# An encoder layer on eight cores: split order of the input weights, banks of the query transposes, the modulation's bias, and unread matmuls at the start

### Which function is being tuned?

```python
mod = jax.nn.silu(c) @ w_ada + b_ada
sh1, sc1, g1, sh2, sc2, g2 = [m[:, None, :] for m in jnp.split(mod, 6, axis=-1)]

u = _layer_norm(x) * (1 + sc1) + sh1
h = u @ w_in
offs = [int(o) for o in np.cumsum(IN_SPLITS)[:-1]]
q_a, k_a, v_a, q_lat, kv_lat, k_rope = jnp.split(h, offs, axis=-1)
...
o_a = _block_attention(q_a, k_a, v_a, GQA_HEAD_DIM ** -0.5)
...
o_m = _block_attention(q_m, k_m, v_m, (MLA_NOPE_DIM + MLA_ROPE_DIM) ** -0.5)
mix = jnp.concatenate([_rms_norm(o_a, grp_norm_a), _rms_norm(o_m, grp_norm_b)], axis=-1) @ w_out
x = _layer_norm(alpha * x + g1 * mix, ln1_g, ln1_b)
u2 = _layer_norm(x) * (1 + sc2) + sh2
f = (jax.nn.silu(u2 @ w_gate) * (u2 @ w_up)) @ w_down
return _layer_norm(alpha * x + g2 * f, ln2_g, ln2_b)
```

### What was edited?

1. `split_in` and `in_lo` make only the two key/value parts of a tile; the query part of tile j is split after the key/value parts of tile j + 1 (`split_q`, `q_w_lo`, with semaphores of its own). TensorE multiplies all three token tiles with the key/value parts at once, and the queries two tiles later as before; the blocks of group 1 come one tile later.
2. Eleven matmuls (`keep_turning`) whose results nobody reads stand in TensorE's queue: 4 before block 3, 1 between block 3 and the transposes of group 0, 6 behind those.
3. The bias of groups 0 and 1 is loaded once, as columns of 8 KB in all, and added in `mod_cols` instead of `mod_rows`; two loads of bias rows of 256 KB go.
4. Transposes of the queries, and of the keys from tile 7, use five banks (0, 1, 4, 5, 6) in turn instead of three.
5. The loop over steps ends at 10. The last key tile's transposes and block 15 come after the scores of head 0, and the rest of group 2 (`mod_rows`, `mod_t`, `mod_cols`) in the attention's steps 1 to 4. A one-element exponential (`warm_table`) is put at step 10.

```diff
-    LAST = 12
+    LAST = 11
...
-    KT_STEP = {4: (0, 1)} | {s: (s - 3,) for s in range(5, 10)} | {10: (7, 8), 11: (9,)}
-    ADA_STEP = {6: (8,), 7: (9,), 8: (10,), 9: (11, 12), 10: (13, 14), 11: (15,)}
-    MOD_STEP = 11
-    BIAS_AT = (2, 6, 14, 22)
+    KT_STEP = {4: (0, 1)} | {s: (s - 3,) for s in range(5, 10)} | {10: (7, 8)}
+    ADA_STEP = {6: (8,), 7: (9,), 8: (10,), 9: (11, 12), 10: (13, 14)}
+    BIAS_AT = (14, 22)
...
+            def kv_first(s):
+
+                w = wkvp[0] if s < PSLOTS else [x[:, 0, :] for x in wkv]
+                out = KV_BANK(s)[:, 0:W_KV]
+                high = lambda: [pe.matmul(out, x[s % U_RING][:, 0, :], w[0][:, :], start=x is uh, stop=False) for x in (uh, ul)]
+                low = lambda: pe.matmul(out, uh[s % U_RING][:, 0, :], w[1][:, :], start=False, stop=False)
+                return high, low
...
-                unit(("kt", s), [tr(kd[r][:, g, :, :], g * P, P) for g in range(KVA)] + [tr(latf[r][:, :], 2 * P, P), tr(krd[r][:, :, :], 3 * P, P, rows_out=DM)], SMALL)
+                unit(("kt", s), [tr(kd[r][:, g, :, :], g * P, P) for g in range(KVA)] + [tr(latf[r][:, :], 2 * P, P), tr(krd[r][:, :, :], 3 * P, P, rows_out=DM)], SMALL if s < 7 else WIDE if s < SLOTS - 1 else (6,))
 
             SMALL = (4, 5, 6)
+            WIDE = (4, 0, 5, 1, 6)
...
+            def keep_turning(n):
+
+                for _ in range(n):
+                    pe.matmul(bank[3][:, :], uh[0][:, 0, :], uh[0][:, 0:4, :], start=True, stop=True)
+
             for s in range(3):
                 x_t(s)
                 ada(s)
+            for s in range(2):
+                for g in range(2):
+                    freed(pe, ("x", s, g))
+            keep_turning(4)
             ada(3)
+            keep_turning(1)
             mod_t(0, (6,))
+            keep_turning(6)
 
             for j in range(KT + Q_LAG):
                 if j < KT:
-                    pe.wait_ge(S["in_lo"], 3 * j + 1)
                     if j == 0:
                         for s in range(2):
                             for g in range(2):
                                 freed(pe, ("x", s, g))
-                    for s in range(2):
-                        kv(s, j)
-                    if j >= 4:
-                        ada(j)
+                        pe.wait_ge(S["in_hi"], 1)
+                        firsts = [kv_first(s) for s in range(2)]
+                        for high, _ in firsts:
+                            high()
+                        pe.wait_ge(S["in_lo"], 1)
+                        for _, low in firsts:
+                            low()
+                    else:
+                        pe.wait_ge(S["in_lo"], 2 * j + 1)
+                        for s in range(2):
+                            kv(s, j)
+                    if j == 0:
+                        for g in range(2):
+                            freed(pe, ("x", 2, g))
+                    pe.wait_ge(S["in_lo"], 2 * j + 2)
+                    kv(2, j)
+                if 5 <= j < KT + 1:
+                    ada(j - 1)
                 j -= Q_LAG
                 if j == 0:
                     freed(pe, ("mod", 0))
-                    for g in range(2):
-                        freed(pe, ("x", 2, g))
                 if j >= 0:
-                    pe.wait_ge(S["in_lo"], 3 * j + 3)
-                    kv(2, j)
+                    pe.wait_ge(S["wq_lo"], j + 1)
                     q_in(j)
...
-                        unit(("qn", g), [tr(head(SAMPLE, 4 * g + h), h * P, P, rows_out=NOPE) for h in range(4)], SMALL)
+                        unit(("qn", g), [tr(head(SAMPLE, 4 * g + h), h * P, P, rows_out=NOPE) for h in range(4)], WIDE)
-                        unit(("qr", g), [tr(qpe[:, HEADS * SAMPLE + 4 * g + h, :, :], h * P, P, rows_out=DM) for h in range(4)], SMALL)
+                        unit(("qr", g), [tr(qpe[:, HEADS * SAMPLE + 4 * g + h, :, :], h * P, P, rows_out=DM) for h in range(4)], WIDE)
-                        unit(("qb", g), [((0, P), h * P, (h + 1) * P, wuk_t[0:NOPE, 4 * g + h, :], nope_t[SAMPLE][0:NOPE, 4 * g + h, :]) for h in range(4)], SMALL)
+                        unit(("qb", g), [((0, P), h * P, (h + 1) * P, wuk_t[0:NOPE, 4 * g + h, :], nope_t[SAMPLE][0:NOPE, 4 * g + h, :]) for h in range(4)], WIDE)
-                if s == MOD_STEP:
-                    mod_t(2)
...
-            freed(pe, ("kt", SLOTS - 1))
+            pe.wait_ge(S["hkv_ready"], SLOTS)
             for g in range(3):
-                freed(pe, ("qb", g))
+                freed(pe, ("qa", g))
             for n in range(STEPS):
+                if n == 1:
+                    for g in range(3):
+                        freed(pe, ("qb", g))
+                if n == 2:
+                    freed(pe, ("kt", SLOTS - 1))
                 if n < NH:
                     if n >= 2:
                         pe.wait_ge(S["exped"], n - 1)
                     scores(n)
+                if n == 0:
+                    kt(SLOTS - 1)
+                    ada(2 * KT - 1)
+                if n == 3:
+                    mod_t(2)
...
+            act.dma_start(bias_cols[:, :, :], i["b_ada_columns"]).then_inc(S["bcols_in"], 16)
...
-                for out, c0, c1, seq in ((wkvp[j % Q_RING][0][:, :], W_Q, W_IN, PROMPT), (wkv[0][:, j, :], W_Q, W_IN, SAMPLE), (wq[j % Q_RING][0][:, :], 0, W_Q, SAMPLE)):
-                    act.activation(out, raw_in[j][:, c0:c1], ACT.Copy, scale=modt[:, seq, 1, j:j + 1]).then_inc(S["in_hi"], 1)
+                for out, seq in ((wkvp[j % Q_RING][0][:, :], PROMPT), (wkv[0][:, j, :], SAMPLE)):
+                    act.activation(out, raw_in[j][:, W_Q:W_IN], ACT.Copy, scale=modt[:, seq, 1, j:j + 1]).then_inc(S["in_hi"], 1)
+
+            def split_q(j):
+
+                act.activation(wq[j % Q_RING][0][:, :], raw_in[j][:, 0:W_Q], ACT.Copy, scale=modt[:, SAMPLE, 1, j:j + 1]).then_inc(S["wq_hi"], 1)
...
             for j in range(KT):
                 split_in(j)
+                if j >= 1:
+                    split_q(j - 1)
...
                 if s == 10:
+                    act.activation(warm[:, :], eps[:, 0:1], ACT.Exp)
                     q_hi("qb", qa_h, P)
...
-                dve.tensor_tensor(mrow[:, :], ADA_BANK[g], bias[:, :], ALU.add).then_inc(S["mod_sum"], 1)
+                ins = dve.tensor_tensor(mrow[:, :], ADA_BANK[g], bias[:, :], ALU.add) if g >= 2 else dve.tensor_copy(mrow[:, :], ADA_BANK[g])
+                ins.then_inc(S["mod_sum"], 1)
...
-                    ins = dve.tensor_scalar(out, src, 1.0, None, ALU.add) if v % 2 else dve.tensor_copy(out, src)
                     if g < 2:
-
-                        link(ins)
+                        link(dve.tensor_tensor(out, src, bias_cols[:, g, :].rearrange("p (q b) -> p q b", b=4), ALU.add))
                         ins = dve.tensor_tensor(out, out, cols[:, 2:4, :, s], ALU.add)
+                    else:
+                        ins = dve.tensor_scalar(out, src, 1.0, None, ALU.add) if v % 2 else dve.tensor_copy(out, src)
...
+            def q_w_lo(j):
+                dve.wait_ge(S["wq_hi"], j + 1)
+                hi, lo = wq[j % Q_RING]
+                dve.scalar_tensor_tensor(lo[:, :], raw_in[j][:, 0:W_Q], modt[:, SAMPLE, 1, j:j + 1], hi[:, :], ALU.mult, ALU.subtract).then_inc(S["wq_lo"], 1)
...
-                if s == MOD_STEP:
-                    mod_rows(2)
-                    mod_cols(2)
...
             for n in range(STEPS):
                 if n < NH:
                     largest(n)
+                if n == 0:
+                    keys_lo(SLOTS - 1)
+                if n == 1:
+                    mod_rows(2)
+                if n == 4:
+                    mod_cols(2)
```

More of the change, by code:

```diff
@@ L103, in encoder_layer @@
     bias, mrow = m("b_ada_rows", [P, 512]), m("mod_rows_sb", [P, 512])
+    bias_cols = m("b_ada_columns", [P, 2, KT])
     gain_qk, gain_lat = m("gain_qk", [P, 2, DA]), m("gain_lat", [P, RQ + RKV])
@@ L111, in encoder_layer @@
     lstats, lmv, lstd = m("ln_stats", [P, 1, 12]), m("ln_mean_var", [P, 1, 2]), m("ln_std", [P, 1, 1])
+    warm = m("warm_table", [P, 1])
     comb, qlast = m("combine", [P, P]), m("quarter_sums", [P, 2])
@@ L244, in encoder_layer @@
     names = """c_in consts_in sums_in tabs_in small_ready c_zero c_ready bias_in ada_used mod_sum mod_out g1_in g2_in
-    x_stat x_root x_hat u_hi u_lo in_hi in_lo kv_done q_pair q_zero q_evac q_part q_sum q_ready q_sq q_root q_rope q_lat q_square q_up q_up_out qm_rope
+    x_stat x_root x_hat u_hi u_lo in_hi in_lo wq_hi wq_lo bcols_in bcols_ready kv_done q_pair q_zero q_evac q_part q_sum q_ready q_sq q_root q_rope q_lat q_square q_up q_up_out qm_rope
     uq_in ukv_in hkv_ready v_hi_done k_root k_inv k_out kt_hi
@@ L535, in _ @@
                     for g in range(2):
-                        unit(("qn", g), [tr(head(SAMPLE, 4 * g + h), h * P, P, rows_out=NOPE) for h in range(4)], SMALL)
```

(53 more changed lines are left out.)

### Where does the old version spend its time?

The page is one execution under the profiler, slowest core; times in us unless marked ns, Lnnn a source line. Parts: engine busy times, 40 slices in busy tenths (PEclk is TensorE's granted clock), DMA queues, the critical chain, the costliest instruction groups (busy, mean ns, idle before and its releaser), DMA issues.

```text
span 423.5 us, 6269 instructions; the slowest of 8 cores (412.0 to 423.5 us)
## 1 busy us (share of the span) xinstructions
PE 368.9 (87%) x2199; PEld 261.0 (62%) x2199; DVE 291.6 (69%) x523; ACT 216.2 (51%) x453; POOL 59.6 (14%) x154
## 2 busy tenths in 40 slices
PE   0649999998998879999899897788699999999991
PEld 0317674897767555776689773664476567666661
DVE  2739914689848746678666648987687688686627
ACT  2427501795355345665666624446565675575520
POOL 0000000654997410000002020000000000000000
PEclk9968999999999877999999999989989999999998
DMA  6999961670223689963004699904948767778501
GB/s 194 333 316 339 327 230 50 170 253 2 99 101 111 213 275 216 331 241 106 2 1 94 218 254 266 364 36 147 364 141 296 245 219 282 286 214 299 192 2 62
DMA packets 21631, 83.55 MB, mean 197 GB/s; under 512 B 3288, under 2 KB 4056, under 8 KB 18528
## 3 DMA queue, kind: packets, MB, share of 16 engines
q1 hardware_dynamic: 20784, 81.76, 59.1%
q0 software_dynamic: 672, 1.33, 1.3%
q10 hardware_dynamic: 144, 0.07, 0.1%
HBM read 82.47 MB, written 0.67 MB: 196 GB/s over the span
## 4 chain that ended last, share of the span: by engine, by line
PE 59%; DVE 17%; DMA 13%; ACT 5%; issue 3%; SPq 2%; DVEq 0%; ACTq 0%
PE banks L349 11%; PE banks L350 10%; PE banks L351 10%; DMA w_ada<-in_w_ada 8%; PE banks L366 7%; DMA piece_raw<-in_w_gu 5%; PE banks L396 4%; PE banks L765 4%; DVE piece_lo L1472 3%; PE banks L652 2%; PE banks L369 2%; PE banks L568 1%; PE banks L418 1%; PE banks L410 1%; ACT piece_hi L1092 1%
## 5 line engine op out<-in xcount | busy, mean ns | idle before, releaser
L1472 DVE TENSOR_TENSOR piece_lo<-piece_raw,piece_hi 128x1024 fp32r<-128x1024 f32 x74 | 88.4, 1222 | 24.0 <-ACT piece_hi L1092 23.6
L1092 ACT ACTIVATE piece_hi<-piece_raw 128x1024 fp32r<-128x1024 f32 x74 | 75.5, 1054 | 18.4 <-DMA piece_raw<-in_w_gu 9.1
L349 PE MATMUL banks<-piece_hi,u_t_hi 128*128 128x512 f32 x88 | 37.7, 429 | 3.8 <-DVE u_t_lo L1595 2.0
L350 PE MATMUL banks<-piece_lo,u_t_hi 128*128 128x512 f32 x88 | 35.3, 401 | 0.0
L351 PE MATMUL banks<-piece_hi,u_t_lo 128*128 128x512 f32 x88 | 35.2, 400 | 0.0
L396 PE MATMUL banks<-w_ada,silu_c 128*32 128x512 f32 x192 | 27.9, 663 | 5.3 <-DMA w_ada<-in_w_ada 5.3
L1080 ACT ACTIVATE probs_t_hi<-banks 128x512 fp32r<-128x512 f32 (+1 forms) x36 | 19.2, 572 | 25.9 <-PE banks L366 25.9
L1432 DVE TENSOR_REDUCE neg_max<-banks 128x1 f32<-128x1024 f32 (+1 forms) x20 | 21.2, 1062 | 13.3 <-PE banks L351 6.7
L366 PE MATMUL banks<-ident,x_tile 128*128 128x128 f32 x80 | 12.2, 294 | 15.8 <-DVE x_tile L1243 13.5
L349 PEld LDWEIGHTS banks<-piece_hi,u_t_hi 128*128 128x128 f32 x88 | 17.1, 194 | 14.0 <-DVE hidden L1629 5.0
L956 ACT ACTIVATE x_hat_t_hi<-banks 128x512 fp32r<-128x512 f32 x20 | 11.0, 594 | 25.7 <-PE banks L366 25.7
(11 more groups left out here) (275 smaller groups left out, 857.9 us busy)
## 6 DMA issues: line engine op xcount, KB each, us to landing
w_ada<-in_w_ada SPq DMA_DIRECT2D x24, 1024.0 KB, 7.6
piece_raw<-in_w_gu SPq DMA_DIRECT2D x44, 512.0 KB, 7.8
piece_raw<-in_w_down SPq DMA_DIRECT2D x22, 512.0 KB, 5.9
x_tile<-in_x SPq DMA_DIRECT2D x10, 512.0 KB, 6.9
w_in_raw<-in_w_in SPq DMA_DIRECT2D x8, 592.0 KB, 20.2
piece_raw<-in_w_out SPq DMA_DIRECT2D x8, 512.0 KB, 9.7
b_ada_rows<-in_b_ada SPq DMA_DIRECT2D x4, 256.0 KB, 10.9
gate<-mod_rows POOLq DMA_DIRECT2D x2, 512.0 KB, 9.0
```

The source lines that it names most:

```text
L349: pe.matmul(out, a[0], b[0], start=start, stop=False)
L350: pe.matmul(out, a[0], b[1], start=False, stop=False)
L1092: act.activation(ring[n % RING][1][:, :], raws[n % RAWS][:, :], ACT.Copy).then_inc(S["w_hi"], 1)
L1472: dve.tensor_tensor(lo[:, :], raw[:, :], hi[:, :], ALU.subtract).then_inc(S["w_lo"], 1)
```

### What were the times without the change?

| | |
|---|---|
| median of 3 runs | 425.83 us (424.7 to 426.45) |
| the profiled execution | 425.29 us |
| span of its slowest core | 423.5 us (cores: 412.0 to 423.5) |
| PE busy | 368.9 us (87%) |
| DVE busy | 291.6 us (69%) |
| ACT busy | 216.2 us (51%) |
| DMA, mean of the span | 197 GB/s, 83.55 MB |
| chain that ended last | PE 59%, DVE 17%, DMA 13%, ACT 5% |
| granted clock, mean by core | 0.947 to 0.977 |

### What was predicted before the run?

Up to 60 us it took DMA transfers (97% and 95%) and TensorE, partly at a low clock, as two close limits. Gains of 2.3 + 2 + 2 + 1 = 7.3 us gave 418.5 us, range 413.5 to 424.

### Faster or slower?

The kernel now needs 1.1% less time.

The ratio to the kernel before is 0.9885, 95% interval [0.9851, 0.9919]: 4.9 us of 425.9 us, between 3.4 and 6.3 us. The median of 15 runs is 423.15 us (418.52 to 427.88), against 425.89 us for 15 runs of the kernel before. In some runs of every kernel the cores of one die are slower at a lower granted clock; such runs stand in the medians and not in the ratio, and an experiment with too few others has no ratio and is read by the stages of its trace.

What follows compares the result with a forecast made beforehand.

Steps and rivals of the forecast that it cites:

- the start: Up to 60 us: fourth modulation block, transposes and first projection matmuls at full clock; shift rows about 2.3 us earlier.
- five banks: At the queries: TensorE stands 1.07 and 1.23 us before two transpose groups; five banks remove most, 2 us.
- the moved modulation: Start of attention: DVE copy, second modulation's transposes and first exponential's wait leave the queue's front; 3 us, 1 comes back.
- a better clock at the first scores: Start of attention: clock was 0.50 for 5 us, costing 2.5 us; fewer gaps win 1 us.
- block, transposes and first products: Before the shift rows: at the full clock these gain 0.9 + 0.5 + some 1.2 us.
- TensorE's own work is conserved and the transfers give only 1.6: Up to 60 us: why the shift rows come about 2.3 us earlier, not all of 3.4.
- 14.3 busy of 15 us: From 45 to 60 us: TensorE's busy time, given as one of two limits lying close together.
- the way to the other side: Unread matmuls end after the first split; earlier attention meets the last modulation transfer; then 428 us; chance of slower 0.05.

Runs made afterwards that it cites:

- the start alone: Kernel before with only the changes up to the shift rows (split order, bias columns, eleven unread matmuls); ratio to before 0.9886, interval [0.9691, 1.008].

### Why the forecast had the right direction, and where its sum was wrong

The forecast was 418.5 us with a gain of 7.3 us (2.3 at the start, 2 from five banks, 2 from the moved modulation, 1 from a better clock at the first scores). The kernel became 4.9 us faster, ratio 0.9885 [0.9851, 0.9919]. That is the way that was forecast, and the median of 423.15 us lies in the range (413.5 to 424), 0.85 us below its upper end. That it lies there is in part luck: of the four terms one was too small by half, and the other three came to nothing.

**The main cause.** The gain is made before the first matmul of the shift rows, which comes at 60.0 us instead of 64.9 (medians of the eight cores). With the changes up to that point alone the last maximum of attention comes at 223.5 us, with all changes at 223.4, before at 227.7. Two things make it. The order of the splits, with the later places of the modulation blocks, is the larger: with the old order put back in the changed kernel, the shift rows start 3.5 us later, because TensorE (on core 0) waits 0.86, 0.83 and 0.65 us for VectorE's splits and 1.81 us for a modulation block asked for before its transfer has landed. The eleven unread matmuls are the other. Without them the shift rows started 2.3 us later, but all eight cores of that trace were also granted a clock of 0.81 for 12 to 15 us behind 36 us. Ten cores that had such a stretch, the new order and the unread matmuls took 37.8 us from block 3 to the shift rows, the eight without the matmuls 39.3 (36.1 in the changed kernel, which had no such stretch). That leaves some 1.5 us, an estimate from these numbers. With the two bias transfers put back the shift rows start 0.7 us later, which is about the scatter. The three add up to more than 5.0 us; they overlap: in the old order, the unread matmuls and the bias columns together bring the shift rows from 64.9 to 63.4 us.

**The start, 2.3 us forecast, 5.0 measured: the term that was too small.** The clock does cost time there, as forecast, but the price was too high: I put 2.6 us on block, transposes and first products, against some 1.5 us by the estimate above. The price was read from core 5, where in the trace before TensorE idled 2.25 us for block 3, the clock fell to 0.5, and the block took 1.93 us in place of 1.06; on six of the eight cores the block took 1.07 us even then. The Trainium skill, "TensorE: Matmul & The Clock Gate", section "HAM oscillation — how this bites in real kernels", describes waits for transfers behind which the next stage starts at the half clock; by that rule, the trace agrees (granted clock 0.50 to 0.74 from 28 to 34 us on the eight cores before, 1.00 on every core after). The step that failed is "TensorE's own work is conserved and the transfers give only 1.6": I took the stretch for one with a fixed amount of work at two nearly full engines, and gave the new order no term at all. It had one of 3.5 us, the larger part of the gain. From the first projection matmul to the shift rows TensorE took 35.8 us before and 32.0 after, and its idle time in them fell from 2.2 to 0.6 us. The time at the half clock is no idle time, so 14.3 busy of 15 us said nothing about how early the stretch could begin or how fast its matmuls were.

**Five banks, 2 us forecast, nothing measured.** The forecast took two waits, 1.07 and 1.23 us, for waits that more banks remove. The first could not go: it stands ahead of the grouped queries, whose transposes keep the three banks (1.09 us after). The wait ahead of the second group of query transposes grew from 1.23 to 1.83 us on all cores, and from 138 to 144 us the clock was 0.50 to 0.69. The new ring starts at bank 4. The old ring had just given banks 6, 4 and 5 to the three groups of the grouped queries; with three banks the next turn fell on bank 6, which VectorE reads first, with five on bank 4, which it reads second. The forecast counted banks and did not follow the turns. With the order 0, 6, 1, 4, 5 the wait was 0.58 us, the clock there 0.72 to 1.00, and the stretch up to the first scores 15.1 us against 17.6: in that one trace the 2 us were there to be had.

**The moved modulation, 2 us forecast, a loss of 0.9 us with the banks' effect in it.** The forecast took the second modulation and the wait for the first exponential (0.79 + 1.11 us, and 0.69 us in the trace before) for 3 us. The stretch ahead of the scores became 2.5 us shorter, as far as was said. Attention became 3.4 us longer, where 1 us was allowed for. Attention's front asks for blocks 15, 16 and 17 in four steps, and each is loaded only when the one two places ahead has been used; block 17's transfer began at 149.99 us and took 7.88 us, as the chain of waits shows (start, duration, what):

```profile
148.86 1.11 PE banks L397 x8
149.97 0.02 issue
149.99 7.88 DMA w_ada<-in_w_ada
157.87 0.04 issue
157.91 1.07 PE banks L397 x8
```

So the scores came earlier and the transfers did not, and TensorE stood for them inside attention, 2.30 us on this core. The other new wait, 1.55 us on every core, is a bank: the transposes of the modulation took one of the two banks of the probabilities at step 3, and VectorE emptied it at step 4, behind that step's maximum. Emptying it at step 3 and using block 17 at step 4 took 1.7 us off attention and 2.5 of its 6.7 us of idle TensorE. This was the way to the other side that I had named ("TensorE stands for it in the middle of the scores"), priced as an accident of 9.5 us and not as a likely cost of 3.

**The clock at the first scores, 1 us forecast.** It did rise there, from 0.50 to 1.00 on core 5, and at the transposes ahead of it it was 0.61. No gain of it is left to be seen.

**What stays open.** From attention's end to the kernel's end the median core lost 1.3 of the 4.3 us. FFN took 77.2 to 82.3 us on the cores of one and the same kernel, so no cause is read from that. The interval of the time (3.4 to 6.3 us) holds the 4.3 us and not the 3.0 that the traces show at the last store. Nor is it shown how the 3.5 us of the order divide between the splits and the places of the modulation blocks; and with the changes of the first 60 us alone the stretch from the query transposes to the scores was 1.2 us longer than before (21.3 against 20.1), with the cause open.

### What carries over to other kernels?

A stage in which an engine is busy 95% can still be shortened, if part of that is the half clock, or if the order of another engine's work decides when its inputs appear; look at the granted clock and at the first wait of the stage before calling its length fixed. When work moves past a barrier into the next stage, list for each transfer that the next stage needs when its buffer comes free, and for each PSUM bank who holds it on that turn and at which step it is read; a ring with more banks is only wider if its next turn falls on a free one. Unread matmuls are worth trying where TensorE waits for a transfer just ahead of a dense stretch: eleven bought some 1.5 us here and delayed nothing, since they ended 0.17 us before the next real one could begin. And before the difference of two traces is put down to an edit, compare the granted clock of every core in stretches that the edit does not touch.

### What did the runs show of the hardware?

A gap of 1.83 us behind one of 1.09 us, in a stretch of small transposes, came with a granted clock of 0.50 to 0.69 from 138 to 144 us on all eight cores of the changed kernel, and of 0.50 to 0.87 in the four other kernels with the same gap; with a gap of 1.23 us (the start alone) it was 0.50 to 1.00, and with 0.58 us behind 1.07 us 0.72 to 1.00. The gap cost about twice its length here: 1.25 us less of it shortened the stretch by 2.5 us, in one trace. Apart from this, four to eight of the cores were granted 0.81 for 10 to 15 us between 32 and 55 us in some traces, with TensorE busy for all of it (12.00 of 12 us); the way from block 3 to the shift rows was then 37.8 us (ten cores) and not 36.1. And eight cores with the same program differ by 12 us in one execution (408.8 to 420.4 us), partly by which core waits for which transfer; a change that helps the median core by 2.9 us did not show in the slowest one in the one trace taken.
